# w_out row blocks and an output projection in finer steps for tiles 2 and 3, with u and v rows gathered as double rows in sixteen slots

### What is the reference?

```python
x = x + jnp.concatenate([o_diff, o_nsa], axis=-1) @ w_out[l]       # two kinds of attention, then the output projection
x = x + peer_ffn(rms_norm(x, norm_ffn_g[l]), peer_w_q[l], peer_sub_keys[l], peer_u[l], peer_v[l])
return rms_norm(x, final_norm_g)

# peer_ffn, for each chunk xc of 128 tokens: 8 heads, 16 experts of 16384 chosen for each token and head
q = (xc @ w_q).reshape(PEER_CHUNK, PEER_HEADS, 2, PEER_DKEY // 2)
s = jnp.einsum('chpk,hpnk->chpn', q, sub_keys)
...                                                                # e: indices of the 16 best experts
gate = jax.nn.softmax(cv, axis=-1)
h = jax.nn.gelu(jnp.einsum('cd,chkd->chk', xc, u[e]))
return jnp.einsum('chk,chkd->cd', gate * h, v[e])
```

### What was edited?

For units 16 to 31 the tables of u and v are joined into one table of rows of 8 KB, built on the host, and one gather reads both halves into one of sixteen slots (128 KB of each partition where the two rings took 64 KB). Weights are made for four rows at a time, during the unit itself, and the v sums follow four rows behind the dots. The sums of a tile's units stay in two PSUM banks of their own until the tile's last unit. For tiles 2 and 3, w_out is loaded as eight row blocks, six of them as soon as the differential attention is done and two once the last softmax is; the projection is done in eight steps of two blocks each where it had four, norms and transposes are moved to match, and most of units 7 to 13 hold eight steps where they held seven. The final norm's weights are loaded later. The diff, cut to its core:

```diff
+BATCH = 4
+ENTRY_ROWS = ((0,), (1,), (2,), (4,), (5,), (6,), (8,), (9, 10))
+ROWS_AT = (36, 44, 52, 60, 68, 84, 92, 100, 108, 116, 124, 164, 132, 140, 148, 156)
...
-        wo = {0: at(132, KD, D), 2: at(36, KD, D)}
+        wo0 = at(132, KD, D)
+        wo2 = [at(k, D) for k in (40, 44, 48, 52, 68, 72, 56, 60)]
...
-        hx = [at(164, 1, D), at(168, 1, D), at(68, GT, D)]
+        hx = [at(164, D), at(168, D), at(76, D), at(80, D)]
...
+        rows_uv = [at(k, 2 * D) for k in ROWS_AT]
+        diag_uv = at(17, 2 * (BATCH - 1), P)
...
-        g_fin = at(76, D)
+        g_fin = at(20, D)
...
-        u_d, v_d = A["peer_u"][0], A["peer_v"][0]
+        u_d, v_d, uv_d = A["peer_u"][0], A["peer_v"][0], A["peer_uv"]
...
-                  2: [SEVEN, SEVEN, SEVEN, SEVEN, EIGHT, EIGHT, SEVEN, SEVEN]}
+                  2: [SEVEN, EIGHT, EIGHT, EIGHT, EIGHT, EIGHT, EIGHT, EIGHT]}
...
                     load_chunk(k)
+                elif kind == WO_DIFF:
+                    sy.wait_ge(s_mx, ends[1] + diffs)
+                    for r in range(4):
+                        load(wo2[r], wo_d[:, r, :], s_wo2_diff)
+                    for r in (4, 5):
+                        load(wo2[r], wo_d[:, r, :], s_wo2_dv)
                 else:
-                    sy.wait_ge(s_mx, ends[2])
-                    load(wo[2], wo_d, s_wo[2])
-                    load(g_fin, A["final_norm_g"].partition_broadcast(P), s_gfin)
+                    sy.wait_ge(s_sm, NMAPS)
+                    for r in (6, 7):
+                        load(wo2[r], wo_d[:, r, :], s_wo2_nq)
+            sy.wait_ge(s_hx, NT)
+            load(g_fin, A["final_norm_g"].partition_broadcast(P), s_gfin)
             for t in range(NT):
...
+            def row_free(n, j):
+                if isinstance(n, int) and n == GU:
+                    if j == 0:
+                        g.wait_ge(s_hx, NT)
+                        turn()
+                    elif 7 <= j < 12:
+                        g.wait_ge(s_dot, TOPK * (GU - 1) + min(10 + 2 * (j - 7), TOPK))
+                        turn()
+                    elif j >= 12:
+                        last = RING + 2 * (j - 12) + 1
+                        if on_dve(last):
+                            g.wait_ge(s_vdv, VD * (n - 1) + (last // 4 + 1))
+                            turn()
+                            last -= 1
+                        g.wait_ge(s_vmm, VP * (n - 1) + (pe_rows(last) + 1))
+                        turn()
+                elif on_dve(j):
+                    g.wait_ge(s_vdv, VD * n + (j // BATCH + 1 - VD))
+                    turn()
+                else:
+                    g.wait_ge(s_vmm, VP * n + (pe_rows(j) + 1 - VP))
+                    turn()
+            def row_gather(n, slot, j):
+                g.indirect_dma_start(rows_uv[j], None, uv_d,
+                                     bass.IndirectOffsetOnAxis(eidx[:, slot, j:j + 1], 0)).then_inc(s_row[j], 16)
+            def unit_uv(n, slot):
+                g.wait_ge(s_prep, n + 1)
+                turn()
+                for j in range(TOPK):
+                    if isinstance(n, int) and n == GU and j < RING:
+                        v_gather(n - 1, (slot - 1) % 4, 2 * j, True)
+                        v_gather(n - 1, (slot - 1) % 4, 2 * j + 1, True)
+                    row_free(n, j)
+                    row_gather(n, slot, j)
...
                 unit(n, n % 4)
-            with g.Fori(GU // 4, NU // 4) as quad:
+            for n in range(GU, GU + 4):
+                unit_uv(n, n % 4)
+            with g.Fori(GU // 4 + 1, NU // 4) as quad:
                 for s in range(4):
-                    unit(quad * 4 + s, s)
-            for j in range(TOPK):
-                v_gather(NU - 1, (NU - 1) % 4, j, True)
+                    unit_uv(quad * 4 + s, s)
...
+            def weights_uv(n, b):
+                act.wait_ge(s_arg, 2 * batches(n) + (2 * b + 2))
+                act.activation(th_uv[:, b % 2, :], arg[:, b % 2, :], ACT.Tanh, scale=GELU_S).then_inc(s_th_uv, 1)
+                act.wait_ge(s_th_uv, batches(n) + (b + 1))
+                for r in range(BATCH):
+                    one = gated[:, b % 2, r:r + 1]
+                    ins = act.activation(wgt_uv[:, b % 2, r:r + 1], th_uv[:, b % 2, r:r + 1], ACT.Identity, scale=one,
+                                         bias=one)
+                ins.then_inc(s_w_uv, 1)
+                act.wait_ge(s_w_uv, batches(n) + (b + 1))
+                if not (isinstance(n, int) and n == GU and b < 2):
+                    act.wait_ge(s_vmm, n * VP + (BATCH - 1) * (b - 1))
+                for r in range(BATCH - 1):
+                    act.activation(diag_uv[:, (b % 2) * (BATCH - 1) + r, :], ident, ACT.Copy,
+                                   scale=wgt_uv[:, b % 2, r:r + 1]).then_inc(s_dg, 1)
...
+                old = isinstance(n, int) and n < GU
                 for j in range(TOPK):
...
-            def out_product(g, a, c):
+            def out_product(c):
                 for k in range(KD):
-                    ins = mm(ps[6 + c][:, :], mixT[g][:, k, a * P:(a + 1) * P], wo[g][:, k, c * 512:(c + 1) * 512],
+                    ins = mm(ps[6 + c][:, :], mixT[0][:, k, 0:P], wo0[:, k, c * 512:(c + 1) * 512],
                              start=k == 0, stop=k == KD - 1)
...
+            def out_part(a, k):
+                for c in range(2):
+                    if a and k == 0:
+                        pe.wait_ge(s_x2, 2 * GROUPS[2][0] + c + 1)
+                    ins = mm(ps[6 + c][:, :], mixT[2][:, k, a * P:(a + 1) * P], wo2[k][:, c * 512:(c + 1) * 512],
+                             start=k == 0, stop=k == KD - 1)
+                    if k == KD - 1:
+                        ins.then_inc(s_wo_ps, 1)
...
                 else:
-                    if 2 <= s < 6:
-                        a, c = divmod(s - 2, 2)
-                        t = GROUPS[g][a]
+                    if 2 <= s < 10:
+                        a, pair = divmod(s - 2, 4)
                         if s == 2:
                             pe.wait_ge(s_mixT, 2 * GROUPS[g][-1] + 2)
-                            pe.wait_ge(s_wo[g], 16)
-                        if a == 1:
-                            pe.wait_ge(s_x2, 2 * GROUPS[g][0] + c + 1)
-                        out_product(g, a, c)
-                    elif s in (7, 8):
-                        a = s - 7
+                            pe.wait_ge(s_wo2_diff, 64)
+                        elif s == 4:
+                            pe.wait_ge(s_wo2_dv, 32)
+                        elif s == 5:
+                            pe.wait_ge(s_wo2_nq, 32)
+                        for k in (2 * pair, 2 * pair + 1):
+                            out_part(a, k)
+                    elif s in (10, 13):
+                        a = (s - 10) // 3
                         pe.wait_ge(s_hx, GROUPS[g][a] + 1)
...
                              start=j == 0, stop=j == TOPK - 2)
+                ins.then_inc(s_vmm, 1)
+            def v_sum_uv(n, slot, j):
+                t = GROUPS[NG - 1][slot % 2]
+                opens = isinstance(n, int) and n < GU + GT and j == 0
+                closes = isinstance(n, int) and n >= NU - GT and j == TOPK - 2
+                if opens:
+                    pe.wait_ge(s_hxT, 2 * NT)
+                pe.wait_ge(s_dg, n * VP + (pe_rows(j) + 1))
+                for c in range(2):
+                    ins = mm(sum_banks(t)[c][:, :], diag_uv[:, (j // BATCH % 2) * (BATCH - 1) + j % BATCH, :],
+                             rows_uv[j][:, D + c * 512:D + (c + 1) * 512], start=opens, stop=closes)
                 ins.then_inc(s_vmm, 1)
...
                             head_part(part, g)
-                    if not (isinstance(n, int) and n == 0) and not on_dve(j):
-                        v_sum(n - 1, (slot - 1) % 4, j)
+                    if not on_dve(j):
+                        if isinstance(n, int) and 0 < n < GU:
+                            v_sum(n - 1, (slot - 1) % 4, j)
+                        elif not (isinstance(n, int) and n in (0, GU)) and j < BATCH:
+                            v_sum_uv(n - 1, (slot - 1) % 4, TOPK - BATCH + j)
                     if prep and j == J_SCORES:
...
                         step(*places[(n, j)])
+                    if isinstance(n, int) and n == GU:
+                        if j < RING:
+                            for row in (2 * j, 2 * j + 1):
+                                if not on_dve(row):
+                                    v_sum(n - 1, (slot - 1) % 4, row)
+                        else:
+                            for row in ENTRY_ROWS[j - RING]:
+                                v_sum_uv(n, slot, row)
+                    elif not (isinstance(n, int) and n < GU) and not on_dve(j) and j >= BATCH:
+                        v_sum_uv(n, slot, j - BATCH)
...
             early_head(1)
-            for n in range(GU):
+            for n in range(GU + 4):
```

(142 more changed lines are left out.)

3 lines of the change are left out of this document (2 added, 1 removed).

### What did one profiled run look like?

One profiled execution on the slowest core, in us unless ns is written; L12 is line 12 of the kernel. 1 busy time (PEld: TensorE's weight loads), 2 busy tenths in 40 slices (PEclk: granted clock), 3 DMA queues, 4 the chain that ended last, 5 costly groups with the idle time before them and its releaser, 6 DMA issues.

```text
span 1812.6 us, 17347 instructions
## 1 busy us (share of the span) xinstructions
PE 1392.1 (77%) x4200; PEld 726.4 (40%) x4200; DVE 1262.7 (70%) x3058; ACT 319.9 (18%) x956; POOL 1132.0 (62%) x1036
## 2 busy tenths in 40 slices
PE   7999956787778889899798575767676667686666
PEld 3466744444344545455444232323232323232222
DVE  1102329898678898988849777777777678777763
ACT  3002312131122223332202111111111111111002
POOL 0000016687777567677747777777777677777773
PEclk9999876898999899999899788988888888888888
DMA  7523029899999999999998999999999999999997
GB/s 263 176 72 149 1 78 395 299 375 381 409 409 409 370 335 382 392 351 370 400 399 314 374 376 376 382 369 401 388 403 395 344 364 410 389 397 368 353 388 263
DMA packets 171977, 610.41 MB, mean 337 GB/s; under 512 B 19767, under 2 KB 30135, under 8 KB 167268
## 3 DMA queue, kind: packets, MB, share of 16 engines
q0 software_dynamic: 147456, 536.94, 77.3%
q1 hardware_dynamic: 24420, 72.40, 10.9%
HBM read 606.61 MB, written 6.06 MB: 338 GB/s over the span
## 4 chain that ended last, share of the span: by engine, by line
DVE 31%; PE 29%; DMA 18%; issue 16%; POOL 4%; ACT 1%; DVEq 1%; POOLq 0%; SPq 0%; ACTq 0%
DMA arena<-in_peer_v,eidx 13%; PE bank L1120 10%; DVE arena L1464 10%; PE bank L876 6%; DVE arena L1470 5%; POOL arena L592 4%; DMA arena<-in_peer_u,eidx 3%; PE bank L979 3%; PE bank L874 2%; PE bank L1019 2%; DMA arena<-in_w_out 2%; PE bank L928 1%; DVE arena L1308 1%; DVE arena L1251 1%; PE bank L966 1%
## 5 line engine op out<-in xcount | busy, mean ns | idle before, releaser
L1120 PE MATMUL bank<-arena 128*128 128x512 f32 x1536 | 845.4, 694 | 325.2 <-DMA arena<-in_peer_v,eidx 211.1
L592 POOL DMA_INDIRECT arena<-in_peer_u,eidx x512 | 554.6, 1083 | 456.4 <-DVE eidx L1366 261.5
L1464 DVE CUSTOM_DVE_ANT_0 arena<-arena 128x1024 f32<-128x1024 f32 x512 | 620.1, 1226 | 171.1 <-DMA arena<-in_peer_u,eidx 151.5
L592 POOL DMA_INDIRECT arena<-in_peer_v,eidx x512 | 576.0, 1125 | 206.9 <-issue 139.4
L1120 PEld LDWEIGHTS bank<-arena 128*128 128x128 f32 x1536 | 315.5, 219 | 745.5 <-issue 627.1
L646 ACT ACTIVATE arena<-bank 128x512 f32<-128x512 f32 (+6 forms) x174 | 75.4, 441 | 762.8 <-PE bank L1031 221.8
L1470 DVE SCALAR_TENSOR_TENSOR arena<-arena,wgt 128x1024 f32<-128x1024 f32 x128 | 164.5, 1285 | 26.1 <-DMA arena<-in_peer_v,eidx 24.8
L1019 PEld LDWEIGHTS bank<-arena 128*128 128x128 f32 x768 | 130.4, 217 | 81.3 <-issue 60.4
L1019 PE MATMUL bank<-arena 128*128 128x128 f32 (+1 forms) x768 | 149.3, 341 | 14.7 <-DMA arena<-in_peer_sub_keys 13.2
L808 ACT ACTIVATE arena<-arena,wgt 128x128 f32<-128x128 f32 x384 | 115.7, 387 | 21.6 <-DVE wgt L1490 21.6
L876 PE MATMUL bank<-arena 128*128 128x512 f32 x256 | 110.4, 593 | 1.1 <-ACT arena L668 1.1
(11 more groups left out here) (138 smaller groups left out, 926.8 us busy)
## 6 DMA issues: line engine op xcount, KB each, us to landing
arena<-in_peer_w_q SPq DMA_DIRECT2D x24, 1024.0 KB, 8.1
arena<-in_w_in SPq DMA_DIRECT2D x10, 1024.0 KB, 5.1
arena<-in_w_out SPq DMA_DIRECT2D x2, 4096.0 KB, 22.2
arena<-in_peer_u,eidx POOLq DMA_INDIRECT x512, 7.1
arena<-in_peer_v,eidx POOLq DMA_INDIRECT x512, 7.0
arena<-in_w_out SPq DMA_DIRECT2D x8, 512.0 KB, 9.1
bias_copies<-bias_rows SPq DMA_DIRECT2D x1, 3840.0 KB
arena<-in_peer_sub_keys SPq DMA_DIRECT2D x24, 128.0 KB, 9.7
```

Of the source, the lines that this page charges most:

```text
L592: g.indirect_dma_start(ring[:, j % RING, :], None, table, bass.IndirectOffsetOnAxis(eidx[:, slot, j:j + 1], 0)).then_inc(sems[j % RING], 16)
L1120: ins = mm(ps[c][:, :], diag[:, pe_rows(j), :], v_ring[:, j % RING, c * 512:(c + 1) * 512], start=j == 0, stop=j == TOPK - 2)
L1464: v.tensor_tensor_reduce(r, r, hx_of(t), 1.0, 0.0, ALU.mult, ALU.add, hdot[:, slot % 2, j:j + 1]).then_inc(s_dot, 1)
```

### What were the times without the change?

| | |
|---|---|
| time, median of 3 runs | 1824.53 us (1821.33 to 1826.34) |
| the profiled execution | 1814.38 us, its span 1812.6 us |
| busy share of the span | PE 77%, VectorE (DVE) 70%, POOL 62%, ScalarE (ACT) 18% |
| bytes moved | 610.41 MB, mean 337 GB/s |
| gathers of u and v | 512 and 512, median 7.1 and 7.0 us to landing |
| chain that ended last | DVE 31%, PE 29%, DMA 18%, issue 16%, POOL 4% |

### What happened to the run time?

The edit saved 3.9% of the run time.

The changed kernel takes 1752.47 us (1750.85 to 1754.44, 4 runs) against 1823.16 us of before in the same comparison: a ratio of 0.9607, interval 0.9584 to 0.9631, 3.9% faster and 71 us where 38 were forecast. The profiled execution took 1753.33 us, its span is 1751.2 us.

The account below looks back on a forecast made before the run. The prediction took the DMA transfers to bound the expert units, at 45.8 us each. From 1824.5 us it took 37 for the higher rate and 6 for the w_out row blocks, added 5 for the end: 1786 us, range 1760 to 1815.

Parts of the forecast that it names:

- the transfers bound: Expert units of tiles 2 and 3: 17.4 MB at 380 GB/s, 45.8 us; at 400 GB/s 43.5, giving back 37 us over sixteen.
- half as many: Expert units: u and v come in one gather, so POOL issues half as many; no time was put on it.
- The ceiling: Expert units: the same kind of work ran at 409 GB/s from 500 to 600 us; 400 GB/s was assumed after the change.
- More slots keep the engines fed: Expert units: sixteen 8 KB slots keep more under way when an engine is late, so the drop between units should fill.
- The w_out blocks: w_out load of tiles 2 and 3: row blocks loaded ahead give back about 6 us of the low stretch behind it.
- The end: After the last landing: dots, weights and diagonals of the last four rows follow as well, about 5 us more.
- The rival: Weights' VectorE-ScalarE-VectorE path: VectorE stands 3 us four times a unit, 48 us against 45.8, giving 1860 us; chance of slower 0.09.

### Why the prediction named the right side and missed the size

**The direction was right, the time was outside the range.** 1786 us (1760 to 1815) was forecast for a kernel of 1824.5 us; 1752.5 us was measured, a gain of 71 us, nearly twice the 38.

**The step that failed: "the transfers bound" an expert unit, and their rate would rise from 380 to 400 GB/s.** It rose to 421, because POOL, which the sum put at nothing, had held it down, and because rows of 8 KB move faster than rows of 4 KB. A unit of 17.4 MB so takes 41.3 us in place of 45.8, and sixteen of them give back 4.5 x 16 = 72 us, not 37. The main cause of the outcome is this rate, and three kernels split it. With each slot of the changed kernel filled by two gathers of 4 KB rows it took 1788.6 us, at 392 to 407 GB/s. With POOL relieved and rows of 4 KB kept (the v half came by plain transfers of rows that are not the chosen ones), it took 1772.1 us at a flat 409. With double rows it took 1752.5 us at 421. So of the 71 us, about 17 came from POOL issuing fewer gathers and about 20 from the longer row; the other 30 to 35 came with the sixteen slots, the new order, the w_out blocks and the finer projection steps. Each share is good to a few us only, as the runs of one kernel spread by 4 to 10 us.

**What had been overlooked was POOL.** Before the change it issued gathers almost without a pause, about 1.1 us in each and 0.3 us between two, 2.8 us for the two of a row, and waited for other engines only 19 us in 600. The prediction named "half as many" gathers as a fact of the change and gave it no price; POOL's busy share of 62% of the span, and of 73 to 79 us in 100, does look like slack. Extra memsets on POOL behind each double row confirm its part from the other side: up to 2.4 us of POOL a row the time stayed within 4 us (1752.7 and 1755.9 us), and at 2.6 us, the transfers' own time for a row, the kernel took 1768.3 us. What stays open is why about a third of the gathers take longer than 0.94 us; if none did, a pair would need 2.5 us by this estimate, less than the 2.6 us that a double row took after the change, and POOL would not have been the limit.

**The ceiling was taken from the wrong place.** 409 GB/s from 500 to 600 us was read as the best that the same work does, and 400 was chosen below it. It is the ceiling of 4 KB rows; the change leaves it behind with rows of 8 KB. It was reached there although POOL issued no more gathers than later, 68 in 100 us or some 36 MB, because other loads brought the remaining 5 MB of the 41. From 1200 to 1300 us 73 gathers brought 38 of 39 MB. That longer rows might move faster was not considered at all.

**More slots keep the engines fed: right, and more than was said.** With eight slots of 8 KB the kernel took 1867.1 us at about 354 GB/s, slower than before the change. The new order holds a row through its batch's dots, weights and sum, so it needs the slots. What the new order and the slots each brought of the 30 to 35 us was not separated.

**The w_out blocks: about 6 us forecast.** With the one late load put back the kernel took 1765.0 us, 12 us more (18 by the ratios), while the profiled executions differ by 5 us. The mechanism holds: the low stretch behind the load, 288 GB/s from 940 to 960 us before the change, is gone, and with the late load put back one of 316 GB/s returns. The size lies between 5 and 18 us.

**The end: about 5 us more forecast, 19 measured.** The small steps behind the last landing cost 20.4 us in place of 14.8, as forecast. Unforeseen were the 13 us in front of it, in which 26 GB/s, one DMA engine's worth of sixteen, bring the last rows home. From the end of the bulk of the transfers to the end of the span it is 34 us, before about 15.

**The sum with the measured terms:** 72 for the rate, 5 for the w_out blocks and 19 for the longer end give 72 + 5 - 19 = 58 us by the traces, where the spans differ by 61.4. The forecast of 37 for the rate and that of 5 for the end were both too small, and the first weighs more.

**The rival did not happen.** It had VectorE stand 3 us at each of the four weight steps of a unit, for 1860 us. VectorE does not stand there: behind the three small operations of a batch it goes on with the next work, its adds wait 1.6 us in all for the weights, and its load stays at 78 to 81 us in 100.

### What carries over to other kernels?

An engine that issues gathers can be the limit at 73 to 79% busy: divide the window by the gathers in it, and look whether the idle time before them is "issue" or a wait for a slot. Joining two tables that are read by the same index halves that work and lengthens the row, and here each of the two effects was worth about 1% of the kernel. Depth comes with it: if rows are held longer by a new order of work, the slots must grow in the same change, or it loses.

### What did the runs show of the hardware?

- Transfers in rows of 4 KB, half of them gathers and half plain, stay at 409 GB/s over 650 us, and gathers of 8 KB rows at 420 to 421 over 600 us, 3% apart, at shares of 1.03 and 1.01. The 390 GB/s of before stood at a share of 1.01 as well, with POOL short: the share does not tell the rate.
- A gather of 128 rows holds POOL 0.93 us at least and 1.06 to 1.31 us on average by kernel, some up to 2.0; in the kernels before and after it is 1.1 to 1.2 us whether its rows have 4 or 8 KB. The median is 0.94 us in the kernel before; why some take twice the time was not tried. In the kernel with two gathers for each slot, 47 of the 112 that overlapped one of VectorE's 128x1024 sums took over 0.98 us, and none of the 40 that overlapped its match-replace step, so what VectorE does meanwhile may matter. A plain transfer of 128 rows takes 0.59 us.
- With some 26 us from issue to landing, one DMA engine seems to lag: when the bulk has landed, 26 GB/s, a sixteenth of 421, go on for about 13 us. It shows in the kernel with plain transfers for v too (25 to 26 GB/s from 1735 to 1745 us), and not in the kernel with two gathers for each slot, in which POOL was the limit: there the last v gather landed 6.0 us after its issue. The Trainium skill (DMA: Bandwidth & Descriptors, Latency and other measured facts) names DMA engines 7 and 15 as usually slower than the others; the trace shows one engine's worth behind, but not which it is.
